# Delta and RWKV rounds: transposes and broadcasts moved ahead, copies moved between engines, another way to add the experts' rows

## The diff under test

In the inversion, the copies out of PSUM of the turned matrices (`Tt` at first, `TT` at each later level) go from VectorE to ScalarE, and the first transposes go to banks 2 and 3. In the Delta rounds, round 0's broadcasts, differences and exponentials come ahead of the last projection block, and round 1's come in the last level of round 0's inversion; the scaling of keys and values comes behind the inversion's first level, as four wide operations for sixteen narrow ones, and the scaling of the queries inside the inversion. In the RWKV rounds the transposes of values and keys come ahead of the scores, the scores are made in two parts, ScalarE copies the matrix to be inverted, and VectorE's masks are full width. At the experts' end, the two gathered rows of a token are scaled and added by ScalarE and VectorE for a tile of 128 tokens at a time, TensorE transposes the sum (before: a product with a diagonal matrix of gates for each of the two), and the next norm's squares and sums follow by tiles of tokens. VectorE also makes the low part of the second weight block of layer 1's projection, which GpSimd made. All eight banks are one PSUM tensor.

```diff
-                dve.wait_ge(S("w_high"), BEFORE[first] + 1)
-                nc.vector.tensor_tensor(w_lo[s][:, :], ring[:, s, :], w_hi[s][:, :], ALU.subtract).then_inc(S("w_split"), 1)
-                dve.wait_ge(S("w_split"), BEFORE[first] + 1)
-            high_part(dve, 0, first + 1)
+        def split_weights_dve(dve, first, lows=1):
+
+
+            for b in (first, first + 1):
+                high_part(dve, 0, b)
+                if b < first + lows:
+                    dve.wait_ge(S("w_high"), BEFORE[b] + 1)
+                    nc.vector.tensor_tensor(w_lo[b % RING][:, :], ring[:, b % RING, :], w_hi[b % RING][:, :],
+                                            ALU.subtract).then_inc(S("w_split"), 1)
+            dve.wait_ge(S("w_split"), BEFORE[first] + lows)
 
         def high_part(dve, i, b):
             dve.wait_ge(S(f"weights{b % RING}"), (b // RING + 1 + i) * 16)
...
@@ -331,8 +332,8 @@
                     if li == 0:
                         pe.wait_ge(S(f"inv_tt{g}"), 7 * r + 1)
                         for c in range(CH):
-                            mm = nc.tensor.transpose(bank[g][:, c * P:c * P + P], chunks(TT)[:, c, :], ident)
-                        mm.then_inc(S(f"inv_t_ready{g}"), 1)
+                            mm = nc.tensor.transpose(bank[2 + g][:, c * P:c * P + P], chunks(TT)[:, c, :], ident)
+                        mm.then_inc(S(f"inv_turned{g}"), 1)
                         continue
                     pe.wait_ge(S(f"inv_c{g}"), 7 * r + li + 1)
                     pe.wait_ge(S(f"inv_t{g}"), 6 * r + li)
@@ -367,6 +368,9 @@
                     between(2 * li - 1)
 
         def inv_act(act, r, bufs, between=None):
+            for g, (MT, Tt, TT, X, Cm) in enumerate(bufs):
+                act.wait_ge(S(f"inv_turned{g}"), 6 * r + 1)
+                nc.scalar.activation(Tt, bank[2 + g][:, :], ACT.Copy).then_inc(S(f"inv_t{g}"), 1)
             for li in range(1, 7):
                 for g, (MT, Tt, TT, X, Cm) in enumerate(bufs):
                     act.wait_ge(S(f"inv_x_ready{g}"), 6 * r + li)
@@ -375,6 +379,9 @@
                     else:
                         nc.scalar.activation(chunks(X)[LOWER, :, UPPER], chunks(bank[g])[LOWER, :, UPPER],
                                              ACT.Copy).then_inc(S(f"inv_x{g}"), 1)
+                    if li > 1:
+                        act.wait_ge(S(f"inv_turned{g}"), 6 * r + li)
+                        nc.scalar.activation(TT, bank[4 + g][:, :], ACT.Copy).then_inc(S(f"inv_tt{g}"), 1)
                 if between:
                     between(2 * li - 2)
                     between(2 * li - 1)
@@ -390,18 +397,13 @@
                         pool.wait_ge(S(f"inv_x_ready{g}"), 6 * r + li - 1)
                     nc.gpsimd.tensor_tensor(chunks(Cm), chunks(MT), over4(lvl[li]), ALU.mult).then_inc(S(f"inv_c{g}"), 1)
 
+        def inv_first_dve(dve, r, bufs, g):
+            MT, Tt, TT, X, Cm = bufs[g]
+            dve.wait_ge(S(f"inv_c{g}"), 7 * r + 1)
+            nc.vector.tensor_tensor(chunks(TT), over4(ident), chunks(Cm), ALU.subtract).then_inc(S(f"inv_tt{g}"), 1)
+
         def inv_dve(dve, r, bufs, between=None):
-            for g, (MT, Tt, TT, X, Cm) in enumerate(bufs):
-                dve.wait_ge(S(f"inv_c{g}"), 7 * r + 1)
-                nc.vector.tensor_tensor(chunks(TT), over4(ident), chunks(Cm), ALU.subtract).then_inc(S(f"inv_tt{g}"), 1)
-            for g, (MT, Tt, TT, X, Cm) in enumerate(bufs):
-                dve.wait_ge(S(f"inv_t_ready{g}"), r + 1)
-                nc.vector.tensor_copy(Tt, bank[g][:, :]).then_inc(S(f"inv_t{g}"), 1)
             for li in range(1, 7):
-                if li > 1:
-                    for g, (MT, Tt, TT, X, Cm) in enumerate(bufs):
-                        dve.wait_ge(S(f"inv_turned{g}"), 5 * r + li - 1)
-                        nc.vector.tensor_copy(TT, bank[4 + g][:, :]).then_inc(S(f"inv_tt{g}"), 1)
                 if between:
                     between(2 * li - 2)
                 for g, (MT, Tt, TT, X, Cm) in enumerate(bufs):
@@ -467,10 +469,17 @@
                     ins.then_inc(S("a_conv"), 1)
                 for j in pair(i - 2):
 
+                    if j == 6:
+                        dve.wait_ge(S("a_cols"), 1)
+                        step(nc.vector.tensor_copy(small[:, 16:80], bank[7][:, 0:64]))
                     p = proj[:, j, :]
                     dve.wait_ge(S("head_rstd"), j + 1)
                     nc.vector.scalar_tensor_tensor(out=p, in0=p, scalar=(P ** -0.5 if j < 4 else 1.0), in1=W[6 + j % 2],
                                                    op0=ALU.mult, op1=ALU.mult).then_inc(S("a_unit"), 1)
+                if i == N_IN - N_A - 1:
+                    dve.wait_ge(S("a_unit"), 8)
+                    dve.wait_ge(S("a_silu"), 12)
+                    delta_diff_dve(dve, step, 0)
                 if i == 1:
...
                     if j >= 2:
                         act.wait_ge(S("head_summed"), j - 1)
@@ -529,6 +537,10 @@
 
         def delta_prep_pe(pe):
             for i in range(N_IN - N_A):
+                if i == N_IN - N_A - 1:
+                    pe.wait_ge(S("a_unit"), 8)
+                    pe.wait_ge(S("head_rstd"), 8)
+                    delta_bcast_pe(pe, 0)
                 project_split_pe(pe, N_A + i, 1, 0)
                 for j in pair(i - 1):
                     pe.wait_ge(S("head_squared"), j + 1)
@@ -542,10 +554,8 @@
                             o = a * 32 + c * 8
                             mm = nc.tensor.transpose(bank[7][:, o:o + 8], rows[:, c * P:c * P + P], ident[0:8, 0:8])
                     mm.then_inc(S("a_cols"), 1)
-            pe.wait_ge(S("a_unit"), 8)
-            pe.wait_ge(S("head_rstd"), 8)
-
-        def delta_round_dve(dve, step, r, between):
+
+        def delta_diff_dve(dve, step, r):
             for g in range(2):
                 h = 2 * r + g
                 dve.wait_ge(S("a_bcast"), h + 1)
...
@@ -555,29 +565,41 @@
                 step(nc.vector.tensor_copy(glast[:, h, :], bank[4 + g][:, P - 1:T:P]))
                 nc.vector.tensor_tensor(e_rest[:, h, :], glast[:, h, :], cols[:, 0, :, h], ALU.subtract).then_inc(S("a_diff"), 1)
                 nc.vector.tensor_tensor(W[2 + g], proj[:, 4 + h, :], bank[6 + g][:, :], ALU.mult).then_inc(S("a_diff"), 1)
+
+        def by_chunk(ap):
+
+            return ap.unsqueeze(2).broadcast_to([P, CH, P])
+
+        def delta_round_dve(dve, step, r, between):
             for g in range(2):
                 h = 2 * r + g
                 dve.wait_ge(S("a_exps"), h + 1)
-                step(nc.vector.tensor_tensor(chunks(W[6 + g]), chunks(W[g]), over4(incl), ALU.mult))
                 dve.wait_ge(S("a_scores"), h + 1)
                 nc.vector.tensor_tensor(a_bufs(r)[g][0], bank[g][:, :], W[g], ALU.mult).then_inc(S(f"inv_mt{g}"), 1)
+                step(nc.vector.tensor_tensor(chunks(W[6 + g]), chunks(W[g]), over4(incl), ALU.mult))
                 step(nc.vector.tensor_tensor(PT[h], bank[2 + g][:, :], W[6 + g], ALU.mult))
-                step(nc.vector.tensor_tensor(proj[:, h, :], proj[:, h, :], W[4 + g], ALU.mult))
-                step(nc.vector.scalar_tensor_tensor(out=nbeta_e[:, h, :], in0=e_col[:, h, :], scalar=-1.0,
-                                                    in1=cols[:, 1, :, 4 + h], op0=ALU.mult, op1=ALU.mult))
+            for g in range(2):
+                inv_first_dve(dve, r, a_bufs(r), g)
             for g in range(2):
                 h = 2 * r + g
                 dve.wait_ge(S("a_turned"), h + 1)
-                for c in range(CH):
-                    nc.vector.tensor_scalar(chunks(ktok[h])[:, c, :], chunks(bank[4 + g][:, :])[:, c, :],
-                                            e_rest[:, h, c:c + 1], None, ALU.mult)
-                    ins = nc.vector.tensor_scalar(chunks(proj[:, 8 + h, :])[:, c, :], chunks(bank[6 + g][:, :])[:, c, :],
-                                                  cols[:, 1, c, 4 + h:5 + h], None, ALU.mult)
-                ins.then_inc(S("a_tok"), 1)
+                nc.vector.tensor_tensor(chunks(ktok[h]), chunks(bank[4 + g][:, :]), by_chunk(e_rest[:, h, :]), ALU.mult)
+                nc.vector.tensor_tensor(chunks(proj[:, 8 + h, :]), chunks(bank[6 + g][:, :]), by_chunk(cols[:, 1, :, 4 + h]),
+                                        ALU.mult).then_inc(S("a_tok"), 1)
+
+            def rest(k):
+                if k in (1, 3):
+                    h = 2 * r + k // 2
+                    step(nc.vector.tensor_tensor(proj[:, h, :], proj[:, h, :], W[4 + k // 2], ALU.mult))
+                    step(nc.vector.scalar_tensor_tensor(out=nbeta_e[:, h, :], in0=e_col[:, h, :], scalar=-1.0,
+                                                        in1=cols[:, 1, :, 4 + h], op0=ALU.mult, op1=ALU.mult))
+                if k == 10 and r == 0:
+                    delta_diff_dve(dve, step, 1)
+                between(k)
             dve.wait_ge(S("a_tok"), 2 * r + 2)
-            inv_dve(dve, r, a_bufs(r), between)
-
```

(201 more changed lines are left out.)

6 lines of the change are left out of this document (1 added, 5 removed).

## The program it belongs to

```python
# Delta group, per head and chunk: a unit lower triangular system
decay = exp(where(incl, g[..., :, None] - g[..., None, :], -inf))
a_low = where(strict, einsum('bhnid,bhnjd->bhnij', k_beta, k) * decay, 0.0)
m = a_low + eye(CHUNK)
rhs = concatenate([v * beta[..., None], k_beta * exp(g)[..., None]], axis=-1)
sol = triangular_solve(m, rhs, left_side=True, lower=True, unit_diagonal=True)
# RWKV group, per token
sa = einsum('bhvk,bhk->bhv', state, -kk_t)
state = state * w_t + sa * (kk_t * a_t) + v_t * k_t
o_t = einsum('bhvk,bhk->bhv', state, r_t)
# experts: top group, then two experts of it
hid = silu(einsum('nd,edf->nef', x, w1)) * einsum('nd,edf->nef', x, w3)
y = einsum('nef,efd->nd', hid * combine[:, :, None], w2)
x = x + y                     # followed by the next rms_norm
```

## The kernel as it stood

| | |
|---|---|
| time, median of 3 (lowest to highest) | 2136.91 us (2131.34 to 2138.41) |
| profiled execution: its time, its span | 2139.29 us, 2137.3 us |
| PE busy / PE weight loads | 1790.4 us (84%) / 1267.7 us (59%) |
| DVE, ACT, POOL busy | 870.8, 459.7, 519.5 us |
| chain that ended last, by engine | PE 73%; DVE 15%; ACT 4%; issue 3%; DMA 3%; POOL 2% |
| mean granted clock of TensorE | 0.913 of full speed |

### One profiled run, no edit

One profiled execution on the slowest core, in us unless ns is written; L12 is line 12 of the kernel. 1 busy time (PEld: TensorE's weight loads), 2 busy tenths in 40 slices (PEclk: granted clock), 3 DMA queues, 4 the chain that ended last, 5 costly groups with the idle time before them and its releaser, 6 DMA issues.

```text
span 2137.3 us, 21396 instructions
## 1 busy us (share of the span) xinstructions
PE 1790.4 (84%) x7980; PEld 1267.7 (59%) x7980; DVE 870.8 (41%) x1427; ACT 459.7 (22%) x817; POOL 519.5 (24%) x334
## 2 busy tenths in 40 slices
PE   6997877668887998794999689977779997949995
PEld 3875666367774587472444468866645775624444
DVE  3177575566653122323222132679941313222222
ACT  2034312512211020311000111444430203110001
POOL 3432122033330023211000344446610242110001
PEclk9998879789997999897999899989989999979998
DMA  4221700000000233005999412210012320079983
GB/s 163 98 97 56 241 1 1 0 1 1 1 1 20 84 132 118 20 1 218 361 363 372 179 42 96 98 39 1 1 34 85 132 104 20 0 264 364 372 315 138
DMA packets 40984, 247.72 MB, mean 116 GB/s; under 512 B 3920, under 2 KB 5968, under 8 KB 23504
## 3 DMA queue, kind: packets, MB, share of 16 engines
q1 hardware_dynamic: 28608, 200.62, 25.6%
q0 software_dynamic: 7696, 29.36, 3.9%
q10 hardware_dynamic: 4608, 16.78, 1.9%
HBM read 206.90 MB, written 39.85 MB: 115 GB/s over the span
## 4 chain that ended last, share of the span: by engine, by line
PE 73%; DVE 15%; ACT 4%; issue 3%; DMA 3%; POOL 2%; DVEq 0%; SPq 0%; ACTq 0%; POOLq 0%
PE bank L1728 10%; PE bank L217 8%; PE bank L273 7%; PE bank L274 7%; PE bank L275 7%; PE bank L1738 5%; PE bank L341 3%; PE bank L176 3%; PE bank L214 3%; DVE work L463 2%; PE bank L1363 2%; PE bank L1778 2%; PE bank L360 2%; PE bank L1745 1%; PE bank L349 1%
## 5 line engine op out<-in xcount | busy, mean ns | idle before, releaser
L273 PE MATMUL bank<-x_hi,w_hi 128*128 128x512 f32 x752 | 303.1, 403 | 21.4 <-DVE w_lo L231 10.2
L274 PE MATMUL bank<-x_lo,w_hi 128*128 128x512 f32 x752 | 297.2, 395 | 0.0
L275 PE MATMUL bank<-x_hi,w_lo 128*128 128x512 f32 x752 | 296.7, 395 | 0.0
L243 POOL TENSOR_TENSOR w_lo<-ring,w_hi 128x2048 fp32r<-128x2048 f32 x44 | 206.2, 4688 | 293.7 <-DVE w_hi L237 293.7
L1728 PE MATMUL bank<-ring,proj 128*128 128x512 f32 x512 | 226.7, 596 | 0.0
L273 PEld LDWEIGHTS bank<-x_hi,w_hi 128*128 128x128 f32 x752 | 144.1, 192 | 61.3 <-issue 19.7
L310 DVE COPY proj<-bank 128x512 f32 (+3 forms) x55 | 33.7, 613 | 348.5 <-PE bank L275 268.2
L259 POOL TENSOR_TENSOR x_lo<-hT,x_hi 128x512 fp32r<-128x512 f32 x48 | 71.1, 1509 | 405.4 <-ACT x_hi L251 305.9
L274 PEld LDWEIGHTS bank<-x_lo,w_hi 128*128 128x128 f32 x752 | 144.2, 192 | 31.4 <-issue 2.1
L275 PEld LDWEIGHTS bank<-x_hi,w_lo 128*128 128x128 f32 x752 | 144.0, 191 | 30.8
L1728 PEld LDWEIGHTS bank<-ring,proj 128*128 128x128 f32 x512 | 95.1, 191 | 109.3 <-issue 107.2
(11 more groups left out here) (397 smaller groups left out, 2908.5 us busy)
## 6 DMA issues: line engine op xcount, KB each, us to landing
ring<-in_wst SPq DMA_DIRECT2D x71, 1024.0 KB, 4.8
ring<-in_moe SPq DMA_DIRECT2D x32, 2048.0 KB, 9.5
ring<-in_moe SPq DMA_DIRECT2D x32, 1024.0 KB, 11.1
proj<-sorted_rows SPq DMA_DIRECT2D x32, 512.0 KB, 4.4
sorted_rows<-proj ACTq DMA_DIRECT2D x32, 512.0 KB, 9.2
sorted_rows<-con POOLq DMA_DIRECT2D x1, 12288.0 KB, 55.1
xT<-in_x SPq DMA_DIRECT2D x1, 2048.0 KB, 9.9
proj<-in_mem SPq DMA_DIRECT2D x2, 1024.0 KB, 5.7
```

Source lines behind the costliest of these rows:

```text
L243: nc.gpsimd.tensor_tensor(w_lo[b % RING][:, :], ring[:, b % RING, :], w_hi[b % RING][:, :], ALU.subtract).then_inc(S("w_split"), 1)
L273: nc.tensor.matmul(bk[:, :], wh[:, t, sl], x_hi[:, t, :], start=(t == 0), stop=False)
L274: nc.tensor.matmul(bk[:, :], wh[:, t, sl], x_lo[:, t, :], start=False, stop=False)
L275: mm = nc.tensor.matmul(bk[:, :], wl[:, t, sl], x_hi[:, t, :], start=False, stop=(t == DT - 1))
```

## On the chip

New time over old: 0.9693, so faster.

The changed kernel takes 2068.94 us (median of 4, 2066.00 to 2073.82) against 2135.13 us (median of 4, 2131.34 to 2138.41) for the kernel before: a ratio of 0.9693, 95% interval 0.9666 to 0.9720, or 66 us less. The profiled executions lie further apart, 2137.3 and 2063.5 us of span, since one was slower and the other faster than its median; the two traces are therefore 74 us apart and not 66.

A forecast was written before the change was run, and what follows sets the result against it. The prediction took the kernel as bound by a single chain, in which TensorE mostly waits for VectorE and ScalarE where the change acts. Its terms summed to 92 us, less 7 given back: 85 us saved, 2052 us, range 2022 to 2084.

The forecast's parts named there:

- Delta set-up: Delta rounds, first broadcast to the inversion's first product: early broadcasts and later scaling save about 11 and 10 us, 21 us.
- Delta levels: Delta inversions: with copies on ScalarE, TensorE's about 5 us sets the period, saving 1.2 us per level, 12 us.
- RWKV levels: RWKV inversion levels, which hold more of TensorE's own work: 4 us saved in all.
- four RWKV score stages: RWKV, scores to first product: transposes first and ScalarE's matrix copy cut 17.9 us to 9.7, 8 us four times, 32 us.
- experts' ends: From first combining product to the norm's logarithm, 23.8 us: 12 us less in each layer, 23 us.
- the price of the early broadcasts: Delta set-up: broadcasts done under the last projection block still cost TensorE some 3.4 us.
- about 7 us behind: Experts' end: the last tile's scaling, adding, transposes, stream addition, squares and sums take about 7 us after its last row.
- The give-back of 7 us: Taken off the sum: 7 us for ScalarE's copies queueing between one another and VectorE's weight splitting ahead of the last stage.

## Looking back

### Why the prediction was right, and where its steps missed

The prediction gave 2052 us with a range of 2022 to 2084; measured were 2068.94 us, 66 us less than before, inside the range and in the forecast direction, but 17 us above the point.

**Main cause.** The gain comes mostly from VectorE and ScalarE work that stood in the chain between a score product and the first product of an inversion and was taken out of it. The largest part is the RWKV score stage: four stages lasted 74.50 us before and 42.67 after, and with that stage alone put back as it was the kernel took 2104.04 us, 35 us more than the changed kernel's 2068.94. Next come the Delta rounds: with the scaling of keys, values and queries put back ahead of the inversion the kernel took 8.7 us more than the changed kernel on the same chip, and with the level copies back on VectorE 12 us more by the median, 8 by the trace.

| part | forecast, us | from the traces, us |
|---|---|---|
| Delta set-up, both rounds | 21 | 18.0 |
| Delta levels, both rounds | 12 | 11.3 |
| RWKV levels | 4 | 3.3 |
| four RWKV score stages | 32 | 31.8 |
| experts' ends, both layers | 23 | 7.5 |
| sum | 92 | 71.9 |

Of the 20 us that the sum is short, some 15 are the experts' ends. The prediction had taken 7 us off its sum as a reserve, and that took up a part of them.

**RWKV scores: right.** Transposes first, masks at full width and ScalarE's copy of the matrix were to save 8 us in each of four rounds. The stages went from 20.68, 17.94, 17.94 and 17.94 us to 12.60, 10.33, 9.83 and 9.91. In the chain the sixteen VectorE operations, some 7.3 us, became about 5 us of VectorE, and the late transposes with their three ScalarE copies, 4.8 us, became 1.46 us of transposes at the front. Which of the three changes gives how much no run tells.

**Delta and RWKV levels: the size right, the limit half right.** With the copies of the turned matrix on ScalarE, TensorE's own work was to set the period of a level at about 5 us. The period fell from 6.27 to about 4.8 us; the five periods of the two Delta rounds saved 6.9 and 4.4 us, where 12 us were forecast, and the RWKV levels 3.3 where 4 were. TensorE alone fills the chain only in the last two periods (4.85 and 4.72 us in round 0). In the first three, 14.53 us together, the chain still runs through VectorE's subtraction, query scaling and token shift, and that these come out as long as TensorE's work was not foreseen.

**Delta set-up: the size nearly right, the reason half wrong.** Two things together were to save 21 us: broadcasts, differences and exponentials done ahead under the last projection block, and the scaling put behind the first level. Measured, with the last block's delay counted, are 9.0 us in each round, 18 us. But the first of the two brings nothing: with them back at the head of each round the kernel took 2061.43 us (the middle one of three), and its output projection began at 612.43 us, not later than the 614.32 and 613.02 of the changed kernel. That the total came out near the forecast with one of its two causes idle is in part luck.

The step that failed is the price of the early broadcasts, 3.4 us of TensorE. In the trace the last block ended 4.8 us later than before: TensorE stopped from 217.98 to 219.38 for the heads' norms (table load, logarithms and exponentials of ScalarE, then two products on VectorE), the four broadcasts took 3.7 us, and six of the block's first eight products ran at 0.43 us each, at a granted clock of 0.50, the lower of the two levels (1.2 GHz), where they had run at 0.23 (2.4 GHz). In a second trace of the same kernel the block ended 7.1 us later than before, and in a third one with the same instructions up to there 8.7. That took back what the hidden 6.5 us ahead of the scores gave. With the broadcasts late the first score product came at 234.60 us, earlier than with them ahead (235.77 and 238.02). In round 1 VectorE's differences delay the end of round 0: from level 6 to the next score product pass 11.60 us, and 10.38 with the broadcasts late.

The scaling is what paid: from the first score product to the first level product passed 17.25 us before in both rounds, and 9.93 and 10.43 after. With the scaling alone put back ahead it was 15.53 and 17.50 us again.

**Experts' end: the term that was mis-sized.** Adding the two gathered rows of a token on ScalarE and VectorE and letting TensorE only transpose the sum was to save 12 us in each layer, 23 us. Measured were 0.4 and 7.2 us in one pair of traces, 2.2 and 7.4 in another; with the old end put back alone the kernel took 2073.43 us, 4.5 us more, while its ratio to the kernel before, 0.9688, is no higher than the changed kernel's 0.9693. So the new end is worth 6 to 8 us by the traces and at most that by the times. The failed step is that scaling, adding, transposing and squaring the last tile take "about 7 us behind" the last rows. In layer 1 it is 12.1 us, from the last tile's scaling at 2041.45 to the norm's logarithm at 2053.53, and in layer 0 12.2. (That the last rows land some 5 us behind those that the old first product waited for was right: 5.7 us in layer 1.) The chain there:

```profile
2038.95 0.59 ACT proj L1737
...
2040.01 1.05 ACT work L1749
...
2041.10 3.79 PE banks L1847 x16
2044.89 1.37 PE banks L1836 x8
2046.26 1.79 PE banks L1847 x16
2048.05 0.89 PE banks L1836 x8
...
2048.96 1.29 DVE xT L1696 x2
...
2050.34 1.06 ACT work L1749
...
2051.45 2.06 PE banks L1847 x16
2053.53 0.70 ACT work L171
```

L1737 scales a tile of 128 tokens, L1749 squares one, L1847 sums squares on TensorE, L1836 transposes, L1696 adds into the stream. The forecast took all tiles but the last as done when the last one lands. But in ScalarE's program the square of tile 0 stands behind the scaling of tile 2, and in TensorE's the transposes of tile 2 stand behind the sums of tile 0. So TensorE begins at 2041.10 with the sums of the first tile. They last 3.79 us at a granted clock of 0.50, after 18.6 us in which TensorE was busy for 3.9; the sums of the next tile last 1.79 us at 1.00. The last tile's transposes come at 2048.05. The granted clock of the whole end was 0.67. Another order was not run, so what it would give back is open.

In layer 0 the forecast also left out two things of the same moment. VectorE's two subtractions of 2.29 us ran beside GpSimd's gather issues, of which two took 2.42 and 2.72 us, so that the last gather was issued 12.4 us after the first and not 9.7. The rows of the second tile reached ScalarE 16.3 us after the first gather began, where the old first product, which waits for the same rows, came after 10.1 us. With the subtractions given back to GpSimd that stretch was 10.5 us again, but VectorE's next addition lasted 9.43 us instead of 1.28. Either way the end did not shorten. Issues account for 2.7 of the 6.2 us; the fourth gather also took 8.9 us from issue to landing and not 5.2, and why is open.

**The give-back of 7 us** was to come from ScalarE's copies queueing between one another and from the weight splitting. The weight splitting did cost, as just told. The queueing hardly shows: ScalarE is busy for 509.3 us instead of 459.7, but of its copies in all inversion levels only two, of 0.61 and 0.60 us, stand in the chain. The Delta recurrence was 4.5 us longer in the profiled execution; a second trace of the same kernel has 51.79 us against 51.31 before, so the change doesn't cost that.

What stays open: three parts of the mixer put back alone (the old score stage, the old scaling, the level copies on VectorE) account for 34, 11 and 8 us of the 63.6 us by which the output projection begins earlier, each uncertain by some 6 us. The rest was not undone by itself (the first level's copy on ScalarE, the columns copied early so that the second head's broadcasts need not wait, and what the parts do together). Nor was the order of ScalarE's squares tried.

### What to carry to other kernels

Look for the work between the last product of one stage and the first of the next, and ask of each operation whether the next product reads it; what it doesn't read goes behind that product, and here that paid nearly in full. Work brought forward under a TensorE-bound block isn't free if TensorE must wait for its inputs or falls to the lower clock there: price the stop and the slow start too. In a pipeline by tiles, write down each engine's program order for the first and last tile before taking "all but the last are done" as given.

### What the runs showed of the hardware

Of two engines that both work in SBUF one can hold up the other for whole instructions. VectorE's operation on two SBUF tiles of 128x1024 took 1.28 us alone and 9.43 us beside two GpSimd subtractions that lasted 8.98 us together (9.00 in the kernel before, where VectorE was idle beside them). The Trainium skill, page "SBUF — State Buffer", section "Who interferes with whom", says that a VectorE instruction with two SBUF inputs contends with a GpSimd instruction that reads SBUF, and that the pair of ports is an exclusive lock; the trace agrees, with its 9.43 us.

It also shows in the levels. Before, a token shift began as GpSimd's masks ended (264.20 us, the masks from 261.94 to 264.54); now they coincide. VectorE's timeline in the changed kernel, and GpSimd's beside it:

```profile
250.27 1.78 DVE L767 TENSOR_TENSOR ring<-proj 128x511 f32<-128x511 f32 x1
...
252.27 1.45 DVE L769 SCALAR_TENSOR_TENSOR proj<-ring,par,proj 128x512 f32<-128x512 f32 x1
```

```profile
250.24 2.94 POOL L398 TENSOR_TENSOR hT<-hT,con 128x512 f32<-128x512 f32 x2 [1.01 <-PE banks L342]
```

The difference (L767) and the update (L769) took 1.78 and 1.45 us, while the same two took 0.68 and 0.75 us where GpSimd was idle. The masks took 2.94 us for two, and 2.60 before. A faster chain moved two engines onto each other.

The gather issues beside VectorE's 128x2048 work took 2.42 and 2.72 us; with its two subtractions taken away and its two casts left they took 1.55 and 0.94.

TensorE's granted clock differs from one execution to the next at the same place of the same program: the recurrence above had 0.74 in one trace and 0.83 in another, and took 55.81 and 51.79 us. One pair of traces can't tell a difference of that size from an effect of a change.
